# Decode tokens' row products side by side in column groups, with the decode tile normalised first

**Trace summary.** The page is one execution under the profiler, slowest core; times in us unless marked ns, Lnnn a source line. Parts: engine busy times, 40 slices in busy tenths (PEclk is TensorE's granted clock), DMA queues, the critical chain, the costliest instruction groups (busy, mean ns, idle before and its releaser), DMA issues. The chain is left out here.

```text
span 4353.8 us, 56303 instructions
## 1 busy us (share of the span) xinstructions
PE 3775.0 (87%) x17949; PEld 2891.4 (66%) x17949; DVE 2903.0 (67%) x6256; ACT 1399.4 (32%) x2282; POOL 1556.7 (36%) x1355
## 2 busy tenths in 40 slices
PE   6999789588999999999478857787679999999994
PEld 4544244367999999999246514344569999999993
DVE  2346558886777777777545512588967777777777
ACT  2101033494333333333111200233763333333331
POOL 0000112493444544545100041112854445445543
PEclk8997899799999999999779967898899999999997
DMA  7888945587989988897476696654468888989984
GB/s 268 265 285 308 305 166 184 194 334 282 316 300 312 309 312 309 308 313 270 160 245 218 213 322 204 221 184 155 187 232 287 314 310 307 312 306 312 310 300 138
DMA packets 482756, 1151.17 MB, mean 264 GB/s; under 512 B 45698, under 2 KB 252563, under 8 KB 479264
## 3 DMA queue, kind: packets, MB, share of 16 engines
q1 hardware_dynamic: 275060, 673.39, 44.8%
q0 software_dynamic: 102272, 366.58, 23.9%
q10 hardware_dynamic: 105296, 109.71, 7.7%
HBM read 952.41 MB, written 197.09 MB: 264 GB/s over the span
## 5 line engine op out<-in xcount | busy, mean ns | idle before, releaser
L1801 PE MATMUL ps<-h_parts_d,u_parts_d 128*128 128x384 f32 x6144 | 1081.8, 335 | 10.8 <-issue 10.8
L1801 PEld LDWEIGHTS ps<-h_parts_d,u_parts_d 128*128 128x128 f32 x6144 | 1073.0, 188 | 16.2 <-issue 11.3
L1813 PE MATMUL ps<-v_parts_d,a_parts_d 128*128 128x512 f32 x4608 | 1057.5, 390 | 0.0
L1813 PEld LDWEIGHTS ps<-v_parts_d,a_parts_d 128*128 128x128 f32 x4608 | 863.9, 188 | 177.3
L274 PE MATMUL ps<-ring,hT 128*128 128x512 f32 (+1 forms) x1344 | 601.8, 606 | 17.8 <-DMA arena<-in_peer_keyT 7.9
L1949 DVE TENSOR_TENSOR u_parts_d<-ring,u_parts_d 128x1024 fp32r<-128x1024 f32 x256 | 313.0, 1223 | 422.3 <-ACT u_parts_d L1848 422.3
L1918 POOL DMA_INDIRECT arena<-in_peer_v,arena x256 | 375.1, 1465 | 409.9 <-DVE arena L1987 351.4
L1850 ACT ACTIVATE v_parts_d<-ring 128x1024 fp32r<-128x1024 f32 x256 | 271.3, 1062 | 725.5 <-PE ps L1813 725.5
L274 PEld LDWEIGHTS ps<-ring,hT 128*128 128x128 f32 (+1 forms) x1344 | 241.1, 183 | 371.3 <-issue 367.1
L1918 POOL DMA_INDIRECT hT<-u_rows,arena x256 | 371.4, 1451 | 158.5 <-issue 97.5
L1918 POOL DMA_INDIRECT x<-in_peer_v,arena x64 | 221.8, 3466 | 505.7 <-DVE arena L1987 485.3
(11 more groups left out here) (308 smaller groups left out, 4075.8 us busy)
## 6 DMA issues: line engine op xcount, KB each, us to landing
ring<-in_peer_uT SPq DMA_DIRECT2D x256, 512.0 KB, 5.9
ring<-in_peer_v SPq DMA_DIRECT2D x256, 512.0 KB, 6.7
arena<-in_peer_uT SPq DMA_DIRECT2D x186, 512.0 KB, 5.5
u_rows<-arena SPq DMA_DIRECT2D x440, 128.0 KB, 4.0
ring<-in_ada_w SPq DMA_DIRECT2D x96, 512.0 KB, 7.4
gates_dense<-arena ACTq DMA_DIRECT2D x24, 2048.0 KB, 6.5
x<-gates_dense ACTq DMA_DIRECT2D x64, 768.0 KB, 12.4
u_rows<-arena SPq DMA_DIRECT2D x76, 512.0 KB, 6.3
```

The costliest lines, as they stand in the source:

```text
L1801: mm = e.matmul(ps[:, tt % 2, 0:ND], w[:, m], hR[:, v, k], start=(k == 0 and n == 0), stop=(k == KC - 1 and n == 2))
L1813: mm = e.matmul(ps[:, 2 + 2 * i + g, :], aR[:, a, tt, cols(i, P)], vR[:, tt, v, g * 512:(g + 1) * 512], start=(begins and n == 0), stop=(e ...
```

**Timings so far.**

| what | value |
|---|---|
| time, median of 3 runs | 4367.45 us (4365.44 to 4367.68) |
| the profiled execution's own time | 4355.51 us |
| its span | 4353.8 us |
| mean granted TensorE clock | 0.927 of full speed |
| TensorE matmul busy | 3775.0 us (87%) |
| VectorE busy | 2903.0 us (67%) |
| ScalarE busy | 1399.4 us (32%) |
| GpSimd busy | 1556.7 us (36%) |
| row products (L274), matmul busy | 601.8 us, 1344 records |

**Reference program.**

```python
def gla_mixer(h, s0, w_in, w_g2, b_g, norm_g, w_o):
    q, k, v, r, gl = jnp.split(h @ w_in, ...)              # v and r: 4 groups of 512 columns
    ...
    return (o * jax.nn.silu(r)) @ w_o, s_fin               # closing: 2 groups

def mla_mixer(h, past_ckv, past_kr, w_in, ...):
    cq, ckv, kr = jnp.split(h @ w_in, ...)                 # latents: 2 groups
    ...
    return o @ w_o, ckv, kr                                # closing: 2 groups

def peer(h, w_q, sub_k1, sub_k2, emb_u, emb_v):
    q = _standardize((x @ w_q).reshape(n, PEER_HEADS, PEER_D_QUERY))   # search: 4 groups
    ...

# in trunk, for each layer:
hm = x * (1 + scale1) + shift1
x = layer_norm(ALPHA * x + gate1 * out, p['ln_g'][l, 0], p['ln_b'][l, 0])
```

**Patch.** Two groups of columns form a pair. The decode tile's matmuls of the two groups are issued alternately, into 32-row ranges of one PSUM bank (`rows`, `samples`), so that they use different column groups of TensorE. Where there are only two groups (`between`: the closings and the latents) the decode tile's products of both groups come between the tiles of group 0 and those of group 1; elsewhere a quarter of them follows each of the second group's tiles. The closing normalises the decode tile first (`order`). Of its 20 turns, four move to the start of VectorE's part of the next modulation. In GLA four turns move from before `ket_done` into the recurrence (3 per tile instead of 2), and SP's order of weight loads, `ada_w` loads and turns changes. The banks and waits follow the new order.

```diff
+            def rows(self, g, t):
+                at = NS_TOK * (g % self.side_by_side) if t == NT - 1 else 0
+                return slice(at, at + TILES[t][1])
...
+            def samples(self, pe, two, s, src, bank):
+                t = NT - 1
                 for kk in range(2):
                     k = 2 * s + kk
+                    for g in (2 * two, 2 * two + 1):
+                        mm = pe.matmul(ps[self.rows(g, t), bank, :], src[:, k, cols(t, NS_TOK)], self.slots[g, s][:, kk * 512:(kk + 1) * 512],
+                                       start=(k == 0), stop=(k == KC - 1), skip_group_check=True)
+                mm.then_inc(used, 5 if s == 3 and not self.between else 1)
+
+            def two_groups(self, pe, two, src, bank_of, before):
+                for h in range(2):
+                    if h and self.between:
+                        for s in range(4):
+                            self.slots[1, s] = ring.take(pe)
+                            self.samples(pe, 0, s, src, bank_of(0, NT - 1))
+                    for t in range(NT - 1):
+                        before(h, t)
+                        self.tile(pe, 2 * two + h, t, src, bank_of(h, t))
+                        if h and not self.between:
+                            if t == 0:
+                                before(0, NT - 1)
+                            self.samples(pe, two, t, src, bank_of(0, NT - 1))
...
             def dve(e):                                    # stage_modulate
+                if turner is not None:
+                    turner.turn(e, VEC_TURNS - 4, VEC_TURNS)
...
+            order = TILES if w_o is None else TILES[4:] + TILES[:4]     # stage_close
...
-                    for t, np_ in TILES:
+                    for t, np_ in TILES[:4]:
                         residual(t, np_, 0)
                         turner.turn(e, HEAD_TURNS + 2 * t, HEAD_TURNS + 2 * t + 2)
-                for t, np_ in TILES:
-                    if w_o is None:
+                for n, (t, np_) in enumerate(order):
+                    if w_o is None or t == NT - 1:
                         residual(t, np_, 0)
                     residual(t, np_, 1)
-                    if w_o is not None:
-                        turner.turn(e, HEAD_TURNS + 2 * t + 10, HEAD_TURNS + 2 * t + 12)
+                    if w_o is not None and n < NT - 1:
+                        turner.turn(e, HEAD_TURNS + 2 * n + 8, HEAD_TURNS + 2 * n + 10)
                     statistics(t, np_)
...
-                turner.steps(e, 26, 36)                    # stage_gla, SP
+                turner.steps(e, 26, 28)
                 weights(20, 24)
-                turner.steps(e, 36, 46)
+                turner.steps(e, 28, 46)
                 at = 46
-                for r, n in enumerate((57, 61, 67, HEAD_TURNS)):
+                for r, n in enumerate((54, 60, 66, HEAD_TURNS)):
                     for j in range(RING):
                         if r == 0 and j == 4:
-                            turner.steps(e, at, 52)
-                            at = 52
+                            turner.steps(e, at, 50)
+                            at = 50
...
-                turner.turn(e, 16, 52)                     # stage_gla, VectorE
+                turner.turn(e, 16, 48)
...
-                    turner.turn(e, 52 + 2 * t, 53 + 2 * t)
+                    turner.turn(e, 48 + 3 * t, 49 + 3 * t)
...
-                    turner.turn(e, 53 + 2 * t, 54 + 2 * t)
+                    turner.turn(e, 49 + 3 * t, 51 + 3 * t)
```

More of the change, by code:

```diff
@@ L258, in build, with __init__ @@
         class RowProduct:
-            def __init__(self, groups, first_slot):
-                self.base, self.first_slot = rows_plan[0], first_slot
-                rows_plan[0] += 4 * groups
+            def __init__(self, groups, first_slot, side_by_side=2):
+                self.base, self.first_slot, self.side_by_side = rows_plan[0], first_slot, side_by_side
+                self.between = groups == 2
+                rows_plan[0] += 4 * groups - self.between
                 self.slots = {}
-            def tile(self, pe, t, src, bank, row=0):
-                np_ = TILES[t][1]
+            def rows(self, g, t):
+                at = NS_TOK * (g % self.side_by_side) if t == NT - 1 else 0
+                return slice(at, at + TILES[t][1])
@@ L269, in tile @@
+            def tile(self, pe, g, t, src, bank):
                 for s in range(4):
-                    if t == 0:
-                        self.slots[s] = ring.take(pe)
+                    if t == 0 and (g, s) not in self.slots:
+                        self.slots[g, s] = ring.take(pe)
                     for kk in range(2):
                         k = 2 * s + kk
-                        mm = pe.matmul(ps[row:row + np_, bank, :], src[:, k, cols(t, np_)], self.slots[s][:, kk * 512:(kk + 1) * 512],
+                        mm = pe.matmul(ps[self.rows(g, t), bank, :], src[:, k, cols(t, P)], self.slots[g, s][:, kk * 512:(kk + 1) * 512],
@@ L275, in tile @@
                                        start=(k == 0), stop=(k == KC - 1))
-                    if t == NT - 1:
-                        mm.then_inc(used, 1)
-                if t < NT - 1:
+                if self.between and (g, t) == (1, NT - 2):
+                    mm.then_inc(used, 4)
+                else:
                     mm.then_inc(rows_made, 1)
-            def quarter(self, pe, slots, src, bank, row, s):
-                np_ = TILES[NT - 1][1]
+            def samples(self, pe, two, s, src, bank):
+                t = NT - 1
@@ L284, in quarter @@
                 for kk in range(2):
                     k = 2 * s + kk
[L286 to L293, removed]
-            def wait(self, e, g, t):
-                if t < NT - 1:
+                    for g in (2 * two, 2 * two + 1):
+                        mm = pe.matmul(ps[self.rows(g, t), bank, :], src[:, k, cols(t, NS_TOK)], self.slots[g, s][:, kk * 512:(kk + 1) * 512],
+                                       start=(k == 0), stop=(k == KC - 1), skip_group_check=True)
@@ L298, in wait @@
+            def wait(self, e, g, t):
+                if self.between and t == NT - 1:
+                    e.wait_ge(used, self.first_slot + 4)
+                elif t == NT - 1 or (self.between and (g, t) == (1, NT - 2)):
+                    e.wait_ge(used, self.first_slot + 8 * (g // 2 + 1))
+                else:
                     e.wait_ge(rows_made, self.base + 4 * g + t + 1)
-                else:
-                    e.wait_ge(used, self.first_slot + 4 * (g + 1))
+        UNITS_OF_TWO = [(0, t) for t in range(NT - 1)] + [(1, t) for t in range(NT - 1)] + [(0, NT - 1), (1, NT - 1)]
@@ L302, in build @@
+        UNITS_BETWEEN = UNITS_OF_TWO[:NT - 1] + UNITS_OF_TWO[-2:] + UNITS_OF_TWO[NT - 1:-2]
+        unit_at = lambda h, t: 5 * h + t if t < NT - 1 else NT - 1
         class RowsOfU:
@@ L524, in columns_out, with stage_modulate @@
             e.tensor_scalar(o[:, 1:b - a:2], v[:, 1:b - a:2], 1.0, None, ALU.add).then_inc(done, 1)
-        def stage_modulate(l, which):
+        def stage_modulate(l, which, turner=None):
             A = Arena(arena_buf, arena_w)
@@ L580, in stage_close @@
             y0 = (l * 6 + (5 if which else 2)) * D
+            order = TILES if w_o is None else TILES[4:] + TILES[:4]
+            place = {t: n for n, (t, _) in enumerate(order)}
             def sp(e):
@@ L594, in pool @@
                 e.wait_ge(*rows_in(64))
-                for t, np_ in TILES:
-                    e.wait_ge(*x_gained(t + 1))
+                for t, np_ in order:
+                    e.wait_ge(*x_gained(place[t] + 1))
                     e.tensor_tensor(x[0:np_, t], x[0:np_, t], lnb[0:np_], ALU.add)
@@ L600, in pe, with bank_free @@
                 if w_o is not None:
[L601 to L605, removed]
+                    def bank_free(g, t):
+                        if unit_at(g, t) >= 8:
+                            e.wait_ge(*z_ready(unit_at(g, t) - 7))
+                    out_rows.two_groups(e, 0, hT, lambda g, t: unit_at(g, t) % 8, bank_free)
                 else:
@@ L617, in act @@
                 e.dma_start(lnb, d["ln_b"][r:r + 1, :].broadcast_to([P, D])).then_inc(rows_in.sem, 16)
-                for t, np_ in TILES:
-                    e.wait_ge(*var_ready(t + 1))
+                for t, np_ in order:
+                    e.wait_ge(*var_ready(place[t] + 1))
                     e.activation(rstd[0:np_, t:t + 1], rstd[0:np_, t:t + 1], ACT.Sqrt).then_inc(std_ready.sem, 1)
-                    e.wait_ge(*coef_ready(t + 1))
+                    e.wait_ge(*coef_ready(place[t] + 1))
                     e.activation(x[0:np_, t], x[0:np_, t], ACT.Identity, bias=shift[0:np_, t:t + 1],
@@ L633, in residual @@
                         out_rows.wait(e, g, t)
-                        y = ps[0:np_, (5 * g + t) % 8, :]
+                        y = ps[out_rows.rows(g, t), unit_at(g, t) % 8, :]
                     elif t < PICK:
```

(75 more changed lines are left out.)

**Estimate beforehand.** Row products were taken as bound by TensorE or by VectorE's DMA-paced turns, the search by VectorE's ranking. Closings with modulations 17, latents 1 and GLA 7 sum to 25 us saved: 4342 us, range 4325 to 4359 us.

**Outcome.** The edit hardly moved the run time (-0.21%).

| what | before | after |
|---|---|---|
| time, median of 20 runs each | 4362.49 us (4354.62 to 4369.22) | 4352.7 us (4345.48 to 4363.62) |
| ratio after / before | | 0.9979, 95% interval 0.9972 to 0.9985 |
| the profiled execution's span | 4353.8 us | 4348.5 us |
| TensorE matmul busy | 3775.0 us | 3708.6 us |
| VectorE busy | 2903.0 us | 2904.0 us |

The account below looks back on a forecast made before the run.

Parts of the forecast that it names:

- Decode products of two groups side by side take the time of one.: Row products: column groups overlap, so one decode group in two vanishes: 6.9 us per closing, 6.9 us latents, 13.7 us GLA.
- The search keeps its count of matmuls and is bound by VectorE's ranking.: Query search: same number of matmuls, VectorE's ranking sets the time; no gain was counted in the sum.
- Four turns fewer take 15 us off the stream, so TensorE's 13.7 us are freed: GLA row products: at some 3.8 us a turn, four fewer turns take about 15 us off, freeing TensorE's 13.7 us.
- The strongest way to the other side: GLA and modulations: moved turns and reordered weight loads cost full transfer time later; time near 4380 us; chance of slower 0.04.
- The four turns go into the recurrence: I keep 7 us.: GLA recurrence: moved turns cost 5 us of VectorE and their transfers, leaving 7 us of the 13.7 us gain.
- Closing 12 us shorter, modulation 3.5 us longer.: Each closing gains about 12 us, the modulation behind it loses about 3.5 us: net 8.5 us, twice, 17 us.
- The closing's term: Each closing: TensorE ends 6.9 us sooner, four turns (5 us) leave VectorE, decode tile no longer last: about 12 us shorter.
- Latents: about 1 us, the turns bind.: Latents: VectorE's turns, not TensorE, set the end, so only about 1 us is gained.

**Why the prediction was wrong: the gain in the search was called nothing, and GLA became longer by a queue and its recurrence.**

The prediction said 4342 us (4325 to 4359). The ratio 0.9979 makes the change worth 9 us; the first measured time of before, 4367.45 us, less the predicted time is 25 us. Of the two largest moves one, in the search, was missed, and the other, in GLA, had the wrong sign. That the kernel became shorter at all was luck: with the search's part alone put back, the rest of the change made the kernel 20 us slower than before (ratio 1.0046).

**The main cause.** The change shortened the two query searches by 14 us each and lengthened GLA by 20 to 25 us; the closings and modulations cancelled to about 2 us. With the search alone put back to one group at a time the kernel took 4379.14 us, about 29 us more than the new one; with GLA alone put back it took 4330.51 us, about 20 us less. What is left is the 9 us measured.

- *"Decode products of two groups side by side take the time of one."* Right. In the search a quarter of one group's product, 4 records, took 1.90 us before, and a quarter of two groups', 8 records, 1.91 us after. GLA's row products took 126.2 us in place of 138.7 us. The Trainium skill, TensorEngine Tiling (Array Packing), section Tiling Modes, lists 128x32 tiles, four of them side by side; the trace agrees, with 16 records over four column groups in 1.92 us of the kernel before.
- *"The search keeps its count of matmuls and is bound by VectorE's ranking."* Wrong, and the costliest misreading: this term stood at 0 and measured 28 us. The count is kept but not the time: the groups of before shared a PSUM bank in separate row ranges, yet only one group's quarter ran at a time. And most of the items were bound by TensorE: in an item of 13.5 us it worked 12.4 us and paused 1.1 us for ScalarE's copies, while VectorE worked 11.9 us. Without a quarter the items stand 12.2 us apart, and there VectorE, with 12.0 us of work, is the limit; the ranking was the next limit and not the first. Five gaps shortened by 1.35 us each and one by 7.1 us (20.7 to 13.5) make 13.9 us of the 14.3 us seen. A look at one item in the timeline of before would have shown TensorE's 7.13 us of products directly after the 1.90 us quarter.
- *"Four turns fewer take 15 us off the stream, so TensorE's 13.7 us are freed"* in GLA. The 15 us are read about right (95.1 us of waits over 36 turns, with 1.25 us of work each, is 3.9 us a turn). Wrong is what the step left out: when a ring slot is given back. The new product holds both groups' weights until the decode product at the pair's end, so SyncE, which issues weight loads and the turns' loads from one queue in program order, stood 23.79 us at four weight loads (2.13 us before) with the turns' loads behind them, and the DMA engines' busy share in that time fell from 0.93 to 0.31. VectorE's copy came 6.4 us later (297.5 against 291.1), not 14 us sooner, and TensorE waited 26.6 us for it. With the same products but each weight load put where its slot is about to be free, the copy came at 278.0 us, 13 us sooner than before the change, and the kernel took 4327.51 us, about 24 us less than the new one. The strongest way to the other side had named turns and weight loads paying full transfer time later; here the transfers were not the limit, a blocked queue was.
- *"The four turns go into the recurrence: I keep 7 us."* That put about 8 us on the recurrence, and the term was too small. From VectorE's copy to the closing's first product it took 159.3 us before and 178.1 us after, 18.8 us more; with the order of the weight loads mended it still took 175.7 us. So even then GLA gains nothing: 13 us are won before the copy and 16 us lost behind it. VectorE's waits in front of turns grew there from 24.9 to 39.9 us (38.5 us with the mended order), and four more turns are 5 us of its work. What makes these waits longer, the places of the turns or the `ada_w` loads ahead of them in the queue, is open.
- *"Closing 12 us shorter, modulation 3.5 us longer."* The net of 8.5 us twice was 1 us twice: 9 us shorter, 8 us longer. The closing's term fails because VectorE and the turns in it bound the closing, not TensorE. With the four turns put back the closing took 94.1 us, against 92.7 us before the change, so that half of TensorE's decode product saved and the decode tile first brought nothing measurable without moving turns; the 9 us came from moving turns out. They cost 8 us in the modulation: 4 us by VectorE's longer part, and 3 us because the keys' load, which starts only at that stage's end, took 5.7 us in place of 2.5 us to let TensorE begin. Directly ahead of it went the search's eight weight loads, which now stood behind the moved turns in SyncE's queue (issued at 565.9 us, at 529.7 us before). That these 4 MB slowed the keys fits the times but was not tried by itself.
- *"Latents: about 1 us, the turns bind."* Right in its mechanism. The products end after 62.4 us in place of 69.4 us, and TensorE then waits 14.3 us for VectorE where it waited 5.9 us; the stretch is 1.5 us longer.

**What to carry to other kernels.**

Before counting the matmuls that a pairing saves, ask when it gives its buffers back, and what else stands behind the load that waits for one: a queue that serves two streams in program order lets the late one starve the other, and its row in the timeline (23.79 us for four loads, with the DMA engines at a share of 0.31) shows it. A stage in which VectorE is busy most of the time need not be bound by VectorE: take one item, and compare the work of each engine in it with the distance of the items (here TensorE 12.4 and VectorE 11.9 of 13.5 us). The second fullest engine says how much can be won. Moving filler work from a stage to the next one pays only if the next stage has room on that engine, and if its own loads neither depend on the stage's end nor stand behind the moved work's loads.

**What was not expected of the hardware.**

Two column groups that alternate matmul by matmul (8 records in 1.91 us) cost the same as one alone (4 records in 1.90 us) and as four groups (16 records in 1.92 us). With TensorE busy 66 us less, the granted clock averaged over the span was 0.922 in place of 0.927; where TensorE now idled in GLA, from 250 to 300 us, the rows show a granted clock of 0.78 against 0.88 before.
